# Splitting GpSimd's low-part subtraction of a weight tile into instructions of two blocks

## The chip, the cores and the metric

The kernel runs on one core of one Trainium2 chip. The metric is device microseconds of one execution; the median of three runs of the kernel before is 2798.6 us (2798.35 to 2800.89). The engines are named as the profile names them: PE (TensorE matmul), PEld (TensorE weight load), DVE (VectorE), ACT (ScalarE), POOL (GpSimd), SP (SyncE, which here only issues DMAs).

## The reference, cut to what matters

The reference is a two-layer network over 512 prompt tokens and 8 sequences of 4 new tokens each, together 544 columns. Each layer normalises, multiplies by a wide input matrix, runs three token mixers (a gated delta rule, a retention, an attention over keys selected by an indexer), gates and adds their outputs, and ends with a convolved, gated feed-forward part:

```
z  = rms(x) @ w_in                                  # 1024 rows, all input projections side by side
br = einsum(stack(o_a, o_b, o_c), w_branch)         # three 512 x 1024 matrices
h  = x + (sum_n sigmoid(gate_n) * br_n) @ w_o
a  = causal_conv(rms(h) @ w_up)                     # 1024 x 5632
y  = h + (silu(a_gate) * a_val) @ w_down            # 2816 x 1024
```

All of it is float32. What the change concerns is only how the weight matrices are made ready for these products.

## The kernel before, in words

Every dense product is done in three passes of a reduced-precision matmul. A weight w is split into a high part `w_hi` (w rounded to the matmul's type) and a low part `w_lo = w - w_hi`, the activations likewise into `uhi` and `ulo`, and PE adds up `w_hi*uhi + w_hi*ulo + w_lo*uhi` (`both_halves`, L962 to L967; `mm3`, L957 to L960, for the gate columns that are worked off in small steps between other work).

A weight tile is 128 output columns of one matrix: 128 partitions by n_k blocks of 128 elements. n_k is 8 (1024 elements a partition) for `w_in`, `w_o` and `w_up`, 4 (512) for `w_branch`, and 6 or 5 (768, 640) for the two tiles into which a column of `w_down` is cut. There are 358 tiles in the two layers. A tile goes through three engines:

- A unit of two tiles is loaded from memory into one of three raw buffers (`w_raw`). The load is issued by ACT (`load_unit`, L698) when POOL is done with the last tile of the unit three places earlier.
- ACT rounds it into one of three `w_hi` buffers (`prep`, L1623 to L1635; every ACT instruction stands under L1615 in the profile). It waits until PE has used the tile three places earlier.
- POOL subtracts, `w_lo = w_raw - w_hi`, in one instruction (`weights`, L916 to L921), and raises the counter `w_lo`. Beside that POOL only makes half of the activations' low parts (L926, L932), 544 elements wide.
- PE waits for the counter at the start of the tile (L971 in `dense_tile`, L989, L1590).

The order of each engine's work is written out by hand, and each engine runs its own list in order. DVE does the rest of the elementwise work, and the places that the prediction steps through are these lines of it: the rotary, the convolutions (L2533, L2536; L2849, L2851, L2854) and the product behind them (L2859, L2863); the masking of keys by sequence in the retention (L2436, for the matmul at L1212); the bias on attention logits (L2482) and the normaliser (L2497) that the transposing matmul at L1289 takes; the inversion of small triangles (L2652, L2655); the mixing of the branches (L2794 multiplies the gate with PE's result and frees PE's bank, L2797 adds, L2781 makes a low part) and the sum of squares after it (L2823, for the matmul at L1016). L2260, L2830 and their kin scale the activations at the start of a layer and of its feed-forward part.

Of the kernel before, what the change touches and what calls it, by code (L numbers as in the profile page):

```python
# [22 lines left out]
F32 = mybir.dt.float32  # L23
F32R = mybir.dt.float32r
I32 = mybir.dt.int32
ALU = mybir.AluOpType
# [539 lines left out]
def layer_program(g, layer):  # L566
# [5 lines left out]
    w_hi, w_lo = always("w_hi_made"), always("w_lo_made")  # L572
# [55 lines left out]
    raw, hi, lo = g.w_raw, g.w_hi, g.w_lo  # L628
# [10 lines left out]
    def raw_of(l, u):  # L639

        return (l * len(UNITS) + UIDX[u]) % NRAW
# [38 lines left out]
    def unit_size(u):  # L680
        return 1024 if u.startswith('br') else FH * P if u.startswith('down') else 2048

    def tile_of(t):

        l, u, i = t
        x = raw[raw_of(l, u)]
        if u.startswith('down'):
            return x[:, 0:FH * P].rearrange("p (k n) -> p k n", n=P)[:, UP_K:FH] if i \
                else x[:, 0:UP_K * P].rearrange("p (k n) -> p k n", n=P)
        x = x[:, 0:unit_size(u)].rearrange("p (k n) -> p k n", n=256)  # L690
        return x[:, :, i * P:i * P + P]

    def split_view(bufs, t):

        n_k, n = tile_of(t).shape[1:]
        return bufs[number(*t) % NSPLIT][:, 0:n_k * n].rearrange("p (k n) -> p k n", n=n)
# [216 lines left out]
    @g.block.gpsimd  # L913
    def _(po):

        def weights(u, i):  # L916

            t = T(u, i)
            po.wait_ge(w_hi.sem, w_hi.at(t))
            po.tensor_tensor(split_view(lo, t), tile_of(t), split_view(hi, t).bitcast(F32), ALU.subtract).then_inc(  # L920
                w_lo.sem, w_lo.next(t))  # L921

        def input_rest(k):

            po.wait_ge(act_out.sem, act_out.at(('uh', k)))
            po.tensor_tensor(g.ulo[:, k, :], ux[:, k, :], g.uhi[:, k, :].bitcast(F32), ALU.subtract).then_inc(  # L926
                pool_out.sem, pool_out.next(('u', k)))

        def hidden_rest(k):

            po.wait_ge(act_out.sem, act_out.at(('hh', k)))
            po.tensor_tensor(g.ulo[:, k, :], g.h_gain[:, k, :], g.uhi[:, k, :].bitcast(F32), ALU.subtract).then_inc(  # L932
                pool_out.sem, pool_out.next(('hn', k)))

        weights(*TILES[0])
        if layer == 0:
            input_rest(1)
            input_rest(3)
            weights(*TILES[1])
            input_rest(5)  # L940
            input_rest(7)
            weights(*TILES[2])
        else:
            weights(*TILES[1])
            weights(*TILES[2])
            for k in range(1, KD, 2):
                input_rest(k)
        for t in TILES[3:]:
            weights(*t)
            if t == ('up0_1', 0):  # L950
                for k in range(1, KD, 2):
                    hidden_rest(k)
# [2072 lines left out]
```

## Time and profile before

| what | value |
|---|---|
| median of the runs | 2798.6 us |
| span of the profiled execution | 2807.6 us |
| PE busy | 2630.4 us, 94% |
| DVE busy | 1485.1 us, 53% |
| ACT busy | 1132.2 us, 40% |
| POOL busy | 825.5 us, 29% (803.8 us of it in the 358 subtractions of L920) |

The profiled execution has no time of its own beside its span from the first to the last instruction, which is 9.0 us above the median of the runs. Durations and positions are of that one execution. A row's idle time is that of its engine just before the instruction; what follows the arrow is the instruction that ended the wait. In the chain of waits a number is the time that the chain spends in an instruction, counted from the end of what came before. PE's instructions are pipelined, so their durations overlap.

### The profile page before, as it was taken

The page shows a single profiled execution, that of the slowest core. Times are in us where ns is not written, and L with a number is a line of the kernel's source. Part 1 is how long each engine was busy: PE and PEld are TensorE (multiplying, and loading weights), DVE is VectorE, ACT ScalarE, POOL GpSimd, SP SyncE. Part 2 cuts the span into 40 slices and gives each one's busy share as a digit, 9 for nine tenths or more (in the row PEclk, how much of TensorE's full clock was granted, in tenths as well). Part 3 has the DMA queues.
Part 4 walks back from the last instruction along what each step waited for, and adds up shares of the span by engine and source line. Part 5 has one row for each costly group of instructions (what it writes and reads, how often), then busy time and mean ns, then how long its engine had stood idle before and what let it go on. Part 6 is the DMA issues. An engine that isn't in the chain of part 4 may idle for free.

```text
span 2807.6 us, 53041 instructions
## 1 busy us (share of the span) xinstructions
PE 2630.4 (94%) x21242; PEld 2446.9 (87%) x21242; DVE 1485.1 (53%) x2221; ACT 1132.2 (40%) x2221; POOL 825.5 (29%) x378
## 2 busy tenths in 40 slices
PE   6999989997999989999979999999799898999999
PEld 5888978787989989999978889887798798999998
DVE  4496757642325756346336847674423366561662
ACT  4532444441224445345444324445222253552553
POOL 2231312221112434444333213122211143444442
PEclk8999999999998999999989989999999798999999
DMA  6333225446635422332333233353565463224222
GB/s 195 90 105 95 92 92 171 127 154 175 211 94 190 149 73 81 84 99 77 103 87 91 68 87 107 113 171 98 177 197 158 129 217 91 66 72 112 79 74 75
DMA packets 386595, 331.98 MB, mean 118 GB/s; under 512 B 54462, under 2 KB 326560, under 8 KB 385838
## 3 DMA queue, kind: packets, MB, share of 16 engines
q10 hardware_dynamic: 261076, 186.25, 22.2%
q1 hardware_dynamic: 125274, 142.34, 16.9%
q8 instruction: 169, 2.77, 0.4%
q14 instruction: 76, 0.62, 0.1%
HBM read 283.46 MB, written 45.07 MB: 117 GB/s over the span
## 4 chain that ended last, share of the span: by engine, by line
PE 78%; DVE 12%; ACT 4%; DMA 3%; issue 2%; SPq 1%; POOL 0%; ACTq 0%; DVEq 0%
PE big L966 52%; PE aux L1036 4%; PE big L958 3%; PE big L960 3%; PE big L959 2%; DVE mx L2291 2%; PE aux L1323 2%; DVE sel L2293 1%; PE big L1382 1%; PE aux L1545 1%; DMA r_sin<-in_state_ret 1%; PE aux L1468 1%; PE aux L1448 1%; DVE s_pT L2293 1%; PE big L1300 1%
## 5 line engine op out<-in xcount | busy, mean ns | idle before, releaser
L920 POOL TENSOR_TENSOR w_lo<-w_raw,w_hi 128x1024 fp32r<-128x1024 f32 (+3 forms) x358 | 803.8, 2245 | 1911.3 <-ACT w_hi L1615 1911.3
L966 PE MATMUL big<-uhi,w_hi 128*128 128x272 f32 x3168 | 698.3, 302 | 41.5 <-DVE ulo L2264 16.4
L966 PE MATMUL big<-uhi,w_lo 128*128 128x272 f32 x3168 | 665.7, 292 | 0.0
L966 PE MATMUL big<-ulo,w_hi 128*128 128x272 f32 x3168 | 663.2, 291 | 0.0
L966 PEld LDWEIGHTS big<-uhi,w_hi 128*128 128x128 f32 x3168 | 506.0, 192 | 101.6 <-issue 73.8
L966 PEld LDWEIGHTS big<-ulo,w_hi 128*128 128x128 f32 x3168 | 507.5, 192 | 0.0
L966 PEld LDWEIGHTS big<-uhi,w_lo 128*128 128x128 f32 x3168 | 505.3, 193 | 0.0
L1615 ACT ACTIVATE w_hi<-w_raw 128x1024 fp32r<-128x1024 f32 (+3 forms) x358 | 341.8, 955 | 269.8 <-PE big L966 210.6
L958 PE MATMUL big<-uhi,w_hi 128*128 128x272 f32 x768 | 245.0, 319 | 1.8 <-ACT gate_out L1615 1.8
L960 PE MATMUL big<-uhi,w_lo 128*128 128x272 f32 x768 | 226.7, 295 | 0.0
L959 PE MATMUL big<-ulo,w_hi 128*128 128x272 f32 x768 | 226.2, 295 | 0.0
L958 PEld LDWEIGHTS big<-uhi,w_hi 128*128 128x128 f32 x768 | 150.3, 196 | 20.1 <-issue 18.9
L959 PEld LDWEIGHTS big<-ulo,w_hi 128*128 128x128 f32 x768 | 150.7, 196 | 0.6
L960 PEld LDWEIGHTS big<-uhi,w_lo 128*128 128x128 f32 x768 | 150.0, 195 | 0.0
L966 PE MATMUL big<-hhi,w_hi 128*128 128x272 f32 x704 | 147.6, 291 | 1.2 <-DVE hlo L2867 1.1
L966 PE MATMUL big<-hhi,w_lo 128*128 128x272 f32 x704 | 145.8, 289 | 0.0
L966 PE MATMUL big<-hlo,w_hi 128*128 128x272 f32 x704 | 145.8, 289 | 0.0
L1615 ACT ACTIVATE f_pad<-big 128x272 f32<-128x272 f32 (+2 forms) x264 | 85.7, 325 | 110.3 <-PE big L966 103.5
L2849 DVE TENSOR_SCALAR f_conv<-f_pad,par 128x560 f32<-128x560 f32 x88 | 45.0, 512 | 154.6 <-ACT f_pad L1615 154.6
L2873 DVE TENSOR_TENSOR x<-x,big 128x544 f32<-128x544 f32 x32 | 23.1, 722 | 191.5 <-PE big L966 191.5
L966 PEld LDWEIGHTS big<-hhi,w_hi 128*128 128x128 f32 x704 | 110.8, 189 | 2.4 <-DVE hlo L2867 2.1
L966 PEld LDWEIGHTS big<-hhi,w_lo 128*128 128x128 f32 x704 | 111.0, 189 | 0.0
(389 smaller groups left out, 3999.8 us busy)
## 6 DMA issues: line engine op xcount, KB each, us to landing
w_raw<-in_w_in ACTq DMA_DIRECT2D x68, 1024.0 KB, 5.7
w_raw<-in_w_up ACTq DMA_DIRECT2D x88, 512.0 KB, 5.1
kpage<-in_cache_k SPq DMA_DIRECT2D x128, 256.0 KB, 2.7
w_raw<-in_w_down ACTq DMA_DIRECT2D x32, 704.0 KB, 4.6
d_conv<-in_cache_v SPq DMA_DIRECT2D x64, 256.0 KB, 3.0
d_pad<-in_cache_v SPq DMA_DIRECT2D x64, 256.0 KB, 3.2
scratch_g<-gate_out ACTq DMA_DIRECT2D x48, 272.0 KB, 2.6
sig<-scratch_g SPq DMA_DIRECT2D x48, 272.0 KB, 3.4
```

The source lines that it names most:

```text
L920: po.tensor_tensor(split_view(lo, t), tile_of(t), split_view(hi, t).bitcast(F32), ALU.subtract).then_inc(w_lo.sem, w_lo.next(t))
L958: pe.matmul(out, wh, xh, start=start, stop=False)
L959: pe.matmul(out, wh, xl, start=False, stop=False)
L960: return pe.matmul(out, wl, xh, start=False, stop=stop)
L966: mm = pe.matmul(out[:, half, 0:HT], w, x[:, half * HT:half * HT + HT], start=first, stop=last)
L1036: mm = pe.transpose(x[0:m, i * pitch:i * pitch + n], s, ident[0:n, 0:n])
L1300: mm = pe.matmul(PJ[0].ap[:, 0, h * P:h * P + P], g.vtok[:, t, h * P:h * P + P], g.probT[j % 2][:, t * P:t * P + P], start=(t == 0), stop= ...
L1323: mm = pe.matmul(bank.ap[h * NS:h * NS + NS, c0:c0 + P], g.s_q[:, h, b * NS:b * NS + NS], g.kT[i % 2][:, h * P:h * P + P], start=(b == 0 a ...
L1615: return ac.activation(out, in_, f, **kw)
L2291: ve.max(mx, sc).then_inc(vec_steps.sem, vec_steps.next())
L2293: ve.match_replace(sc, mx, sc, TAKEN).then_inc(vec_steps.sem, vec_steps.next())
L2849: ts(y, src[:, 0:SW - 2], par('f0', t), None, ALU.mult).then_inc(vec_steps.sem, vec_steps.next())
```

## The change

The one instruction of `weights` becomes a loop over pairs of blocks: two blocks of 128 elements each, 256 elements a partition. A tile of 1024 elements takes four instructions, one of 768 or 640 three (the last of a 640 tile has one block), one of 512 two. Only the last of a tile raises the counter. The other instructions, buffers and waits stay.

```diff
             t = T(u, i)
             po.wait_ge(w_hi.sem, w_hi.at(t))
-            po.tensor_tensor(split_view(lo, t), tile_of(t), split_view(hi, t).bitcast(F32), ALU.subtract).then_inc(
-                w_lo.sem, w_lo.next(t))
+            low, high, whole = split_view(lo, t), split_view(hi, t), tile_of(t)
+            n_k = whole.shape[1]
+            for k in range(0, n_k, 2):
+                ks = slice(k, min(k + 2, n_k))
+                part = po.tensor_tensor(low[:, ks], whole[:, ks], high[:, ks].bitcast(F32), ALU.subtract)
+            part.then_inc(w_lo.sem, w_lo.next(t))
```

## Rows read from the trace of the kernel before

**Rows 1.** Page, part 4: shares of the chain of waits by engine.
```profile
PE 78%; DVE 12%; ACT 4%; DMA 3%; issue 2%; SPq 1%; POOL 0%; ACTq 0%; DVEq 0%
```

**Rows 2.** Groups by line and form, POOL: count, busy us, mean ns, idle before.
```profile
L920 POOL TENSOR_TENSOR w_lo<-w_raw,w_hi 128x1024 fp32r<-128x1024 f32 x246 | 627.8, 2552 | 1565.7 <-ACT w_hi L1615 1565.7
L920 POOL TENSOR_TENSOR w_lo<-w_raw,w_hi 128x512 fp32r<-128x512 f32 x48 | 65.3, 1360 | 176.4 <-ACT w_hi L1615 176.4
...
L932 POOL TENSOR_TENSOR ulo<-h_gain,uhi 128x544 fp32r<-128x544 f32 x8 | 10.8, 1349 | 26.6 <-ACT uhi L1615 26.6
```

**Rows 3.** Single lines of DVE: ns least/median/most, first and last start.
```profile
L2867 DVE TENSOR_TENSOR hlo<-f_act,hhi x44: 724/726/728, 1027.3 to 2730.3; 128x544 fp32r<-128x544 f32 x44
...
L2436 DVE TENSOR_SCALAR rswap<-r_kd,consts x8: 473/476/2109, 249.4 to 1654.7; 32x512 f32<-32x512 f32 x8
...
L2482 DVE TENSOR_TENSOR logit<-logit,bias_near x32: 292/425/1874, 355.2 to 1780.0; 128x256 f32<-128x256 f32 x24, 128x128 f32<-128x128 f32 x8
```

**Rows 4.** Chain of waits, whole span: start us, us, what.
```profile
32.32 2.48 DVE xtok L2248
...
872.14 63.49 PE big L966 x504
...
2726.07 2.41 DVE f_conv L2854
```

**Rows 5.** Timeline of POOL, start of layer 0: start us, us, engine, line.
```profile
43.76 1.36 POOL L926 TENSOR_TENSOR ulo<-xtok,uhi 128x544 fp32r<-128x544 f32 x1 [2.11 <-ACT uhi L1615]
45.08 2.83 POOL L920 TENSOR_TENSOR w_lo<-w_raw,w_hi 128x1024 fp32r<-128x1024 f32 x1
```

**Rows 6.** Chain of waits, the same stretch.
```profile
43.79 1.93 DVE xtok L2260
...
45.74 2.77 DVE xtok L2260
```

**Rows 7.** Timeline of DVE, end of the branch products of layer 0.
```profile
933.84 2.92 DVE L2797 TENSOR_TENSOR m<-m,sig 128x544 f32<-128x544 f32 x1
936.88 2.88 DVE L2781 TENSOR_TENSOR ulo<-m,uhi 128x544 fp32r<-128x544 f32 x1
939.80 0.72 DVE L2794 TENSOR_TENSOR sig<-sig,big 128x544 f32<-128x544 f32 x1
```

**Rows 8.** Timeline of POOL, the same stretch.
```profile
933.78 2.41 POOL L920 TENSOR_TENSOR w_lo<-w_raw,w_hi 128x1024 fp32r<-128x1024 f32 x1 [2.15 <-ACT w_hi L1615]
936.79 2.39 POOL L920 TENSOR_TENSOR w_lo<-w_raw,w_hi 128x1024 fp32r<-128x1024 f32 x1 [0.60 <-ACT w_hi L1615]
```

**Rows 9.** Timeline of PE, the same stretch: first matmuls of the output product.
```profile
940.62 0.48 PE L966 MATMUL big<-uhi,w_hi 128*128 128x272 f32 x2 [1.99 <-issue]
```

**Rows 10.** Stretches: us, busy us (count) of PE, PEld, DVE, ACT, POOL; clock; DMA.
```profile
942.00:945.20 3.20, 3.20 (x16) 3.20 (x16) 2.93 (x4) 0.66 (x1) 0.18 (x1) 0.50 0.50 167
```

**Rows 11.** Timelines of POOL, DVE, ACT and PE, first attention step of layer 0.
```profile
354.58 2.36 POOL L920 TENSOR_TENSOR w_lo<-w_raw,w_hi 128x1024 fp32r<-128x1024 f32 x1 [4.06 <-ACT w_hi L1615]
...
355.24 1.85 DVE L2482 TENSOR_TENSOR logit<-logit,bias_near 128x128 f32<-128x128 f32 x1
...
355.98 0.63 ACT L1615 ACTIVATE s_v<-vtok 32x512 f32<-32x512 f32 x1
...
359.05 0.76 PE L1289 MATMUL aux<-norm,prob 128*128 128x128 f32 x2 [2.54 <-DVE norm L2497]
```

**Rows 12.** Timelines of POOL and DVE, and PE's waits, before the feed-forward part.
```profile
991.72 2.34 POOL L920 TENSOR_TENSOR w_lo<-w_raw,w_hi 128x1024 fp32r<-128x1024 f32 x1 [3.59 <-ACT w_hi L1615]
...
992.48 2.17 DVE L2823 TENSOR_TENSOR f_conv<-f_conv,f_pad 128x544 f32<-128x544 f32 x1 [1.15 <-ACT f_pad L1615]
...
PE big L1016 <- DVE f_conv L2823: 4.3, 1, 4.3
```

**Rows 13.** Timelines of DVE and PE, sample part of the retention, layer 0.
```profile
249.36 2.11 DVE L2436 TENSOR_SCALAR rswap<-r_kd,consts 32x512 f32<-32x512 f32 x1
...
251.52 1.20 PE L1212 MATMUL aux<-r_v,rswap 32*128 32x128 f32 x8 [0.35 <-DVE rswap L2436]
```

## The prediction, made before the changed kernel ran

> **What bounds the kernel now.** I read the page's chain of waits first. PE holds 78% of it, DVE 12%, POOL nothing [rows 1], so POOL's own 804 us cannot be what a change to L920 moves directly. Next I read the groups of POOL. All the idle time before the whole tiles, 1565.7 us, ended with ACT's high part [rows 2]: POOL always waits for its work. A longer subtraction is thus covered, if PE's need comes late enough. It does. A tile's buffers come free when PE has used the tile three places earlier, so between that moment and PE's need lie two whole tiles. The shortest are those of the branch products: 24 matmuls at 63.49/504 = 0.126 us, 3.0 us each [rows 4]. Two of them give 6.0 us, in which ACT's rounding and POOL's 1.36 us have to fit.
>
> Then I looked at the 12% of DVE, and here the reader should compare forms. L2867 takes 0.73 us in all 44 cases; L2436 takes 0.47 us as a rule and 2.11 at most; L2482 0.29 or 0.43 and 1.87 at most [rows 3]. A long one always lies beside a POOL instruction, and ends its own free duration after POOL has read its operands: L2482 at 355.24 ends at 357.09, so it did its 0.29 us of work from 356.80, 2.22 us after POOL's start; L2823 at 992.48, with 0.73 us for this width [rows 3], worked from 993.92, 2.20 us after POOL's start [rows 11, 12]. DVE sits out POOL's instruction. The chain has 33 such DVE instructions, from L2248 at 32.32 to L2854 at 2726.07 [rows 4]. Their length less the same form's free length adds up to 50.9 us; 14.1 us of it (12 cases) are beside the 544-wide instructions of L926 and L932, which stay, and 36.8 us (21 cases) beside L920. That is the most that the chain itself offers.
>
> **The change part by part.** *Cost on POOL.* No row has 256 elements. Above, a piece cannot take longer than the 1.36 us of 512 elements; below, not less than a quarter of 2.36 us, 0.59 [rows 2, 11]. A line through 544 (1.35) and 1024 (2.36) gives 2.10 ns an element and 0.75 us for 256; I take that, since both neighbours lie on it. Back to back the next starts 0.04 us before the last record's end (43.76 + 1.36 against 45.08 [rows 5]), so four pieces make 2.88 us, 0.5 more than now (at the ends 2.3 and 5.3). Hidden, for the reason above; without that cover it would be 0.5 us a tile, 246 times.
>
> *How long DVE waits for a piece.* Beside the 544-wide instruction DVE worked from 43.79 + 1.93 - 0.73 = 44.99, 1.23 us after POOL's start [rows 5, 6]. With 2.2 us at 1024 the line gives 0.65 at 256. I take 0.6; the ends are 0 and 1.2.
>
> *Does DVE get in between two pieces?* The same rows show it. POOL's L926 and the L920 behind it stood back to back, DVE had been waiting since 43.79, and it worked from 44.99, before L920's record began at 45.08. L920 then took 2.83 us in place of 2.36 because it waited for DVE, and the next DVE instruction, arriving 0.02 us after the last, lost to it: 45.74 + 2.77 - 0.73 = 47.78, a hold of 2.06 us from 45.72 [rows 5, 6]. So the two take turns. That splits the 21 cases in two kinds.
>
> *Dense places (15 of 21).* Where DVE goes on with short instructions of the same kind (L2248 at the start, L2652, L2854 with L2859 behind it, L2533), each piece stops one of them: 0.6 + 3 x 2.06/4 = 2.1 us of stops against 2.2 in one. I take 0.13 us a case, 2.0 us in all. At the upper price of a piece they would lose up to 2 us each.
>
> *Single places.* Attention, first step: DVE arrives 0.66 us after POOL's start, so it passes at once or behind one piece, 1.0 to 1.55 us earlier. PE had been idle for 2.54 us [rows 11]. ACT's exponential comes only after its copy ends at 356.61, and the normaliser after that, so I take 1.0, twice (two layers): 2.0 us. Sum of squares: DVE arrives at 0.76, meets the second piece and waits about 0.5 in place of 1.44; PE waits 4.3 us for it [rows 12]: 0.9, twice, 1.8 us. Retention: the chain shows a stall of 1.64 us, but PE was idle for only 0.35 us of it [rows 13], so the in-order PE gives 0.35, twice: 0.7 us.
>
> *A place that the chain hides.* At 933.84 and 936.88 DVE lost 2.19 and 2.15 us to two tiles [rows 7, 8], and only then freed PE's bank with L2794 at 939.80. PE started the output product at 940.62 after 1.99 us idle; the profile calls it issue [rows 9], but the start follows L2794's end, 940.52. With waits of 0.6 and 0.5 us L2794 comes near 936.4, before PE's bank is needed at 938.6. The tile's later blocks still wait for ACT, which is held at its next load until POOL has done the second tile, so I take 1.8 of the 2.0, twice: 3.6 us.
>
> Sum: 2.0 + 2.0 + 1.8 + 0.7 + 3.6 = 10.1 us. Of the profiled 2807.6 us that leaves 2797.5; the runs' median lies 9.0 us lower, so I forecast 2798.6 - 10.1 = 2788.5 us.
>
> **A rule that speaks against it.** Rows 5 and 6 show DVE entering between two POOL instructions. The Trainium skill, GPSIMD Engine Reference, section 2.1 (Instruction dispatch), says that consecutive Pool instructions are no barrier between its eight cores: a core starts the next as soon as it has done its share of the last. By that there could be no moment in which nobody reads, and the first rival below would hold. The trace has only this one place on its chain to set against it, and there the wait ended with the first instruction.
>
> **The rivals.** *The port is kept over all four pieces: slower.* For it: the records overlap by 0.04 us. Against it: rows 5 and 6. Price: each of 21 stalls grows by the 0.5 us that a tile gets longer, 10.5 us, and the hidden place by 0.5 twice: 2798.6 + 11.5 = 2810 us. It decides as soon as DVE cannot enter between pieces, whatever else holds; a piece at its upper price does much the same through the dense places.
>
> *The gain is swallowed: within 0.2%.* The single places hang on PE's idle times, and behind each stands another chain (ACT's copies in attention, ACT's held load in the mix). If the hidden place gives 0.5 a layer, attention 0.5, and the dense places nothing, 1 + 1 + 1.8 + 0.7 = 4.5 us remain, less what a piece costs above 0.6: 2796 us. For it: retention, where 1.64 on the chain were 0.35 at PE.
>
> *More comes with it: the clock.* After the idle 1.99 us the granted clock fell to 0.50, 1.2 GHz, from 942.0 to 945.2, and PE did 16 matmuls there, which take 2.0 us at 0.126 [rows 10, 4]. If PE is no longer idle before, 1.2 us return, in two layers 2.4; if the same holds in attention, after its longer idle time, again 2.4. With 1.0 us more from attention: 2783 us. Against it: PE still waits for something at both places.
>
> **How the numbers follow.** This kernel's measurement tells about 0.2%, 5.6 us, from no change. I give my forecast 0.45, the clock on top 0.17, the swallowed gain 0.25, the kept port or dear pieces 0.13. The first two are faster by more than 5.6 us: 0.62. The third is the same: 0.25. The fourth slower: 0.13. The range reaches from 2775 (the clock's case with as much again from stalls that I set at nothing) to 2802, which leaves out most of the slower case.
>
> **What would show it.** L920 should have 984 + 96 + 96 + 96 = 1272 records near 0.75 us (a 640 tile's third is shorter), and POOL be busy 100 to 200 us longer without PE's waits for it growing. L2797, L2482 and L2823 should top out near 1.3 us in place of 2.9, 1.9 and 2.4; PE's idle 1.99 us before the output product and 2.54 in attention should shrink to under 0.7 and about 1.5. L926 and L932 should stop DVE as before. I am wrong if DVE's longest instructions stay beyond 2 us (the port is kept), if PE begins to wait at L971 or L1590 for `w_lo` (POOL too slow), or if the stalls shrink and the span does not (swallowed).

## The result, and the profile after

| | before | after |
|---|---|---|
| median of the runs, same chip | 2799.6 us (4 runs) | 2780.6 us (4 runs) |
| ratio, 95% interval | | 0.9928, 0.9910 to 0.9946 |
| span of the profiled execution | 2807.6 us | 2781.7 us |
| PE busy, and the rest of the span | 2630.4, 177.2 us | 2617.6, 164.1 us |

The change saves 20 us by the ratio (15 to 25), 19 by the medians; the forecast was 10.1. A second measurement, below, gave 0.9924 (0.9912 to 0.9937). The profiled spans differ by 25.9 us, more than the medians: the one profile of before is of a long execution. One run is left out of all ratios: one of the twelve of `e_mix` (below) took 4188 us at a granted clock of 0.553, where the others had 0.958 to 0.962.

The last row of the table is the one to read first. In 25.9 us the first term is 12.8 us of PE's *busy* time, although PE does the same 21242 matmuls; the other 13.1 us are idle time that went. Part of both is chance, as the controls below show.

Page after, parts 1 and 4: busy time of each engine, shares of the chain of waits.
```profile
PE 2617.6 (94%) x21242; PEld 2434.6 (88%) x21242; DVE 1377.2 (50%) x2221; ACT 1131.8 (41%) x2221; POOL 1041.8 (37%) x1292
...
PE 78%; DVE 11%; ACT 4%; DMA 3%; issue 2%; POOL 1%; SPq 1%; ACTq 0%; DVEq 0%
```
POOL is busy 216 us longer and DVE 108 us shorter. DVE's instructions are the same 2221, so the 108 us were waiting inside them.

Groups of POOL by form, after, against [rows 2]: count, busy us, mean ns, idle before.
```profile
L924 POOL TENSOR_TENSOR w_lo<-w_raw,w_hi 128x256 fp32r<-128x256 f32 x1240 | 1005.9, 840 | 1680.3 <-ACT w_hi L1619 1680.3
L924 POOL TENSOR_TENSOR w_lo<-w_raw,w_hi 128x128 fp32r<-128x128 f32 x32 | 14.8, 461 | 0.0
```
1240 and 32 are the 1272 pieces that were expected (L920 is L924 now, and later lines have moved by four too). All of POOL's idle time before the pieces still ends with ACT's high part.

Single lines of DVE, after, against [rows 3]: ns least/median/most, first and last start.
```profile
L2871 DVE TENSOR_TENSOR hlo<-f_act,hhi x44: 724/1067/1082, 1014.0 to 2704.4; 128x544 fp32r<-128x544 f32 x44
...
L2440 DVE TENSOR_SCALAR rswap<-r_kd,consts x8: 474/475/476, 246.4 to 1634.4; 32x512 f32<-32x512 f32 x8
...
L2486 DVE TENSOR_TENSOR logit<-logit,bias_near x32: 291/425/745, 349.2 to 1756.7; 128x256 f32<-128x256 f32 x24, 128x128 f32<-128x128 f32 x8
...
L2801 DVE TENSOR_TENSOR m<-m,sig x32: 724/1128/1184, 885.3 to 2298.3; 128x544 f32<-128x544 f32 x32
L2785 DVE TENSOR_TENSOR ulo<-m,uhi x16: 757/1066/1167, 913.6 to 2303.2; 128x544 fp32r<-128x544 f32 x16
```
Compare the third number with the first. The long stops are gone: 1874 ns at most became 745 in the logits, 2109 became 476 in the retention, 2.92 us became 1.18 in the mix [rows 3, 7]. The first line shows the price: the low parts of the hidden activations never met POOL before (724 to 728; none lies beside a tile), and now most of them take 1067, a stop of 0.34 us, because POOL is longer at work (27 of the 44 lie beside a piece).

The end of the branch products of layer 0, after, against [rows 7 to 9]: timelines of POOL, DVE, ACT and PE.
```profile
924.60 7.30 POOL L924 TENSOR_TENSOR w_lo<-w_raw,w_hi 128x256 fp32r<-128x256 f32 x7 [1.52 <-ACT w_hi L1619]
...
930.35 0.96 DVE L2801 TENSOR_TENSOR m<-m,sig 128x544 f32<-128x544 f32 x1
933.81 1.93 DVE L2785 TENSOR_TENSOR ulo<-m,uhi 128x544 fp32r<-128x544 f32 x2 [2.50 <-ACT uhi L1619]
...
932.62 0.38 ACTq L710 DMA_DIRECT2D w_raw<-in_w_o  x1
933.05 1.35 ACT L1619 ACTIVATE uhi<-m 128x544 fp32r<-128x544 f32 x2 [2.49 <-POOL w_lo L924]
...
934.72 0.49 PE L970 MATMUL big<-uhi,w_hi 128*128 128x272 f32 x2 [0.76 <-DVE ulo L2785]
```
PE's idle 1.99 us became 0.76 (1.45 in layer 1), and its releaser has changed. It waits for a low part of the activations, which waits for ACT's high part, and ACT had sat for 2.49 us at the load of the next unit, until POOL was through. DVE had gone on at once; now POOL is what is late, at 1.04 us for each contended piece.

### The profile page after: what moved, and what is told of

It is laid out like the page before. It is cut to its first block, busy times and chain, and to the rows that moved or that the text cites. A ratio compares the mean times of both kernels' runs of the same rounds, so it can differ in the third digit from the quotient of the medians.

```text
span 2781.7 us, 53955 instructions
## 1 busy us (share of the span) xinstructions
PE 2617.6 (94%) x21242; PEld 2434.6 (88%) x21242; DVE 1377.2 (50%) x2221; ACT 1131.8 (41%) x2221; POOL 1041.8 (37%) x1292
## 4 chain that ended last, share of the span: by engine, by line
PE 78%; DVE 11%; ACT 4%; DMA 3%; issue 2%; POOL 1%; SPq 1%; ACTq 0%; DVEq 0%
PE big L970 52%; PE aux L1040 4%; PE big L962 3%; PE big L964 3%; PE big L963 2%; DVE mx L2295 2%; PE aux L1327 2%; DVE sel L2297 1%; PE big L1386 1%; PE aux L1549 1%; PE aux L1472 1%; POOL w_lo L924 1%; PE aux L1452 1%; DVE s_pT L2297 1%; DMA d_pad<-in_cache_v 1%
## 5 line engine op out<-in xcount | busy, mean ns | idle before, releaser
L924 POOL TENSOR_TENSOR w_lo<-w_raw,w_hi 128x256 fp32r<-128x256 f32 x1272 | 1019.3, 831 | 1680.3 <-ACT w_hi L1619 1680.3
L962 PEld LDWEIGHTS big<-uhi,w_hi 128*128 128x128 f32 x768 | 148.2, 193 | 20.2 <-issue 18.8
L970 PEld LDWEIGHTS big<-hlo,w_hi 128*128 128x128 f32 x704 | 110.7, 189 | 0.0
```

Source lines behind the costliest of these rows:

```text
L924: part = po.tensor_tensor(low[:, ks], whole[:, ks], high[:, ks].bitcast(F32), ALU.subtract)
L962: pe.matmul(out, wh, xh, start=start, stop=False)
L970: mm = pe.matmul(out[:, half, 0:HT], w, x[:, half * HT:half * HT + HT], start=first, stop=last)
```

## The experiments

Each kernel is timed in five rounds beside the kernel before, whose median was 2800.7, 2801.0 and 2801.6 us in the three groups. Gains are worked from the ratio of the runs, times 2800 us, with the 95% interval. Beside each stands the part of the span in which PE was idle (span less PE busy of the page). What that sum can tell, and what not, follows the first three runs.

| kernel | gain, us | PE busy | PE idle |
|---|---|---|---|
| before | | 2630.4 | 177.2 |
| `e_in`: pairs for w_in alone | 11.8 (8.1 to 15.1) | 2620.5 | 173.3 |
| `e_mix`: for w_branch, w_o alone | 5.0 (2.2 to 7.8) | 2622.6 | 173.8 |
| `e_ffn`: for w_up, w_down alone | 3.6 (1.4 to 6.2) | 2618.9 | 171.4 |
| the change | 20.2 (15.1 to 25.2) | 2617.6 | 164.1 |
| `e_same`: the change again | 21.3 (17.6 to 24.6) | 2612.9 | 164.1 |
| `e_half`: four blocks a piece | 12.9 (9.5 to 16.2) | 2610.1 | 168.1 |
| `e_one`: one block a piece | 22.7 (19.3 to 26.3) | 2606.4 | 163.8 |
| `e_rest`: activations' parts in halves too | 21.6 (17.9 to 25.5) | 2612.8 | 165.8 |
| `e_load`: every load held back | 7.8 (4.8 to 10.6) | 2628.8 | 165.1 |
| `e_lmix`: loads held back from w_branch to w_up | 28.0 (23.2 to 32.8) | 2613.6 | 160.3 |
| `e_lmix_whole`: the same, whole tiles | 0.3 (-2.5 to 3.1) | 2619.7 | 175.5 |
| `e_lmix_two`: `e_lmix`, single blocks but in the mix | 26.6 (22.1 to 31.1) | 2613.4 | 159.5 |

**Which tiles give the gain.** One line decides which tiles are cut (here `e_in`; `e_mix` and `e_ffn` name the others):
```
-            for k in range(0, n_k, 2):
-                ks = slice(k, min(k + 2, n_k))
+            step = n_k if u.startswith(('br', 'wo', 'up', 'down')) else 2
+            for k in range(0, n_k, step):
+                ks = slice(k, min(k + step, n_k))
```


> Pairs of blocks only for the tiles of w_in (up to the end of the third mixer); w_branch, w_o, w_up and w_down keep one instruction a tile. Theory A (the forecast's terms with their sizes: start and selection 1.3, attention 2.0, retention 0.7): about 4 us faster than before. Theory B (the dense selection of the indexer and the returned half-clock stretches behind retention and attention carry the surplus; PE's starts in the changed kernel run ahead by 9.0 us at 834 us and gain about 9.6 more in layer 1's same part, of which some 6 belong to a dip and DMA waits that only the one profile of before may have had): 11 to 14 us faster.

> Pairs of blocks only for the tiles of w_branch and w_o. Theory A (the hidden place at the end of the branch products is worth 1.8 us a layer, and the stalls of L2823 stay or go with the tile beside them): 3.6 us faster. Theory B (by the trace of the changed kernel ACT is then held at its load until GpSimd is through with the second tile: 2.6 us in layer 0, 0.4 in layer 1): 3.0 us faster. PE's idle time before the output product 0.8 in layer 0 and 1.5 in layer 1, against 1.99 before. Swallowed: 0 to 1 us. Everything before 830 us is the kernel before, so its profile also shows again how long the half clock near 1655 us lasts there (13.7 us in the one profile of before).

> Pairs of blocks only for the tiles of w_up and w_down. Theory A (sum of squares 0.9 twice, the few dense places of the feed-forward part 0.5): 2.3 us faster. Theory B (PE's starts gain 2.8 us from 990 to 1410 us and 1.5 in layer 1): 4.3 us faster. The three parts of theory B add up to about 20 us, which the whole change gave; if they add up to clearly less, the parts help one another.

Measured: 11.8, 5.0 and 3.6 us, together 20.4; the whole gives 20.2 and 21.3 (18 to 22 were expected of the second measurement if the parts are independent). So the parts add up, within intervals of some 3 us each. The idle times of the table add up too: 3.9, 3.4 and 5.8 us less, together 13.1, which is what the whole change took away (177.2 to 164.1). But that is chance. Of the 5.8 us of `e_ffn` 3.6 went in the two layers' input parts, up to the branch products, where `e_ffn` has the code of before. A better measure is PE's idle time in front of one and the same matmul, against the executions that have the code of before there. Added up over the places that the change reaches, waits for other engines fell by 6.6 us in `e_in`, 1.4 in `e_mix` and 2.5 in `e_ffn`, about 10 of the 20 us. The rest, some 5 us of it in `e_in`, would have to be matmuls at a higher clock; the one profile of `e_in`, of the slowest of its runs, does not show them. For w_in theory B's 11 to 14 us were measured, and theory A's 4 lie outside the interval. The mix agrees with A and with B within its interval. In the feed-forward part the interval holds both; the waits have A's size (2.3).

The three kernels are controls for one another, and they correct the reading of the one profile of before. `e_mix` has the kernel before up to the mix. Layer 1's retention, the same code in both; columns as in [rows 10].
```profile
1650.00:1670.00 20.00, 17.96 (x105) 15.38 (x103) 6.75 (x22) 3.19 (x6) 3.54 (x2) 0.66 0.40 112
```
The same stretch in `e_mix`, where nothing was changed up to there:
```profile
1640.00:1660.00 20.00, 18.62 (x147) 16.34 (x146) 7.13 (x22) 5.49 (x8) 4.74 (x2) 0.91 0.55 159
```
105 matmuls against 147 in 20 us, at a granted clock of 0.66 against 0.91. So that stretch at the lower level (1.2 GHz) belonged to the execution, and the half of the profiled 25.9 us that is PE's busy time is partly chance: `e_lmix_whole`, which the runs can't tell from before, was busy for 2619.7 us. The other half is too. PE's waits for the states that the retention loads, over the whole span (us in total, times, longest), in before and in `e_mix`, the same code again:
```profile
PE aux L1201 <- DMA r_sin<-in_state_ret: 3.5, 3, 1.9
```
```profile
PE aux L1206 <- DMA r_sin<-in_state_ret: 0.7, 3, 0.3
```
In `e_lmix_whole` they are 0.3 us. Waits for other engines do repeat: the one in attention is 2.54 or 2.55 us in before, `e_mix`, `e_ffn` and `e_lmix_whole`, and 1.44 to 1.46 in the two profiles of the change, `e_in` and `e_lmix`.

**The size of a piece.** `e_half` has `for k in range(0, n_k, 4)`, `e_one` has steps of 1.

> Pieces of four blocks: two instructions for a tile of 8, 6 or 5 blocks, one for 4. A piece of 512 elements holds DVE about 1.2 us as the 544-wide one does (2.2 for a whole tile, 0.6 for two blocks). Theory A (the gain grows with the hold taken away, (2.2-1.2)/(2.2-0.6) of 19 us): 12 us faster. Theory B (what counts is that DVE gets in at all and the first wait is under what PE has to spare): as the whole change, 18 us faster or more, since GpSimd is less late. Theory C (only a short hold helps, two long ones stop two DVE instructions as long as one did): under 5 us.

> One block an instruction, eight for a whole tile. The 32 single blocks of the changed kernel took 0.46 us each, and a piece of two blocks, 0.73 us long, stopped DVE for 0.34 to 0.44 us (191 of 277 stalls), one of four blocks, 1.3 long, for 0.8 to 1.0: so a stop is the piece less 0.35 us, about 0.1 us for one block. Theory A (DVE's stops are all that counts): their sum falls from 110 us to under 50, and the kernel is 2 to 5 us faster than the changed one, 22 to 25 us faster than before. Theory B (GpSimd comes too late: eight pieces are 3.4 us, and beside dense DVE work each also waits some 0.5 us for a DVE instruction, 7.4 us a tile against PE's 6.1 us): PE begins to wait for w_lo in the output product and the feed-forward part, and most of the gain is given back: 0 to 12 us faster than before.

Measured: 12.9 and 22.7 us. The group of POOL in `e_half`:
```profile
L925 POOL TENSOR_TENSOR w_lo<-w_raw,w_hi 128x512 fp32r<-128x512 f32 x604 | 849.4, 1423 | 1801.5 <-ACT w_hi L1620 1801.5
```
In `e_one` the group of POOL, a line of DVE, and PE's waits for POOL (total us, times, longest):
```profile
L925 POOL TENSOR_TENSOR w_lo<-w_raw,w_hi 128x128 fp32r<-128x128 f32 x2512 | 1234.3, 526 | 1461.9 <-ACT w_hi L1620 1461.6
```
```profile
L2872 DVE TENSOR_TENSOR hlo<-f_act,hhi x44: 725/937/948, 1013.4 to 2692.4; 128x544 fp32r<-128x544 f32 x44
```
```profile
PE big L971 <- POOL w_lo L925: 0.7, 2, 0.3
```
`e_half` came out at theory A's 12 us, and its interval leaves out B and C: the gain grows as the stop gets shorter. It does not do so alike at every place. With halves PE's wait in attention falls from 2.54 to 1.77 us (1.45 with pairs), but the one in the indexer's selection, shown further below, stays at 3.68 of 3.74. In `e_one` a stop is 0.21 us (937 less 725) against 0.34, and DVE is busy 55 us less than in the changed kernel, but that is worth 1.4 us at the most likely, which lies within the intervals, and 0.3 us of idle time. DVE's waiting was nearly used up as a source of gain. GpSimd's lateness, theory B, is there (1234.3 us busy, two waits of PE for `w_lo`) and hardly costs.

**What stands behind the stops of the 544-wide instructions.** `e_rest` puts these in halves as well (L936 likewise):
```
+            for ts in (slice(0, HT), slice(HT, NT)):
+                part = po.tensor_tensor(g.ulo[:, k, ts], ux[:, k, ts], g.uhi[:, k, ts].bitcast(F32), ALU.subtract)
```


> The changed kernel, and the activations' low parts on GpSimd (544 wide) in two instructions of 272 each as well. On the changed kernel's chain about 14 of the 28.5 us of DVE stops are beside those, 1.17 us each. Theory A (a stop is the piece less 0.35 us: 0.43 us twice instead of 1.2 once): a dozen stops shrink by 0.3 to 0.7, 4 to 8 us faster than the changed kernel, 24 to 28 faster than before. Theory B (there PE waits for GpSimd's own result, the low part of the last block at the layer's start, and two pieces with a DVE instruction in between make it 0.5 us later each): no gain or 1 to 3 us lost, 16 to 20 us faster than before.

21.6 us against 21.3: no gain that the runs can tell, as theory B had it, but the interval holds the lower end of A's 24 to 28 too. DVE's line of the feed-forward start in the changed kernel, then POOL's group and the same line in `e_rest`:
```profile
L2834 DVE TENSOR_TENSOR h_gain<-h_gain,f_act x16: 724/726/1906, 985.1 to 2367.4; 128x544 f32<-128x544 f32 x16
```
```profile
L938 POOL TENSOR_TENSOR ulo<-h_gain,uhi 128x272 fp32r<-128x272 f32 x16 | 16.4, 1043 | 13.6 <-ACT uhi L1621 13.6
```
```profile
L2836 DVE TENSOR_TENSOR h_gain<-h_gain,f_act x16: 724/1171/1319, 985.6 to 2365.0; 128x544 f32<-128x544 f32 x16
```
The longest fell from 1.91 to 1.32 us, but the median rose from 0.73 to 1.17: stops of 1.18 us in six of 16 have become stops of some 0.45 to 0.6 in ten. PE gained by it all the same. Its waits at the start of layer 0's feed-forward part in the changed kernel, then in `e_rest`:
```profile
PE big L970 <- DVE ulo L2839: 6.7, 4, 4.1
PE big L970 <- POOL ulo L936: 1.0, 3, 0.3
```
```profile
PE big L972 <- DVE ulo L2841: 4.1, 1, 4.1
PE big L972 <- POOL ulo L938: 1.2, 3, 0.8
```
7.7 us became 5.3; in layer 1 7.0 became 5.5. That is the least of A's 4 to 8 us, at this place alone. PE's idle time in all rose, since `e_rest` waited 3.5 us for the retention's states, where the changed kernel waited 0.3 and 0.9. Whether the edit saves time stays open.

**ACT's held load.** In `e_load` ACT issues a unit's load ahead of its next rounding:
```
+            late_load(n - 1)
             if n >= NSPLIT:
                 ac.wait_ge(*last_use(every[n - NSPLIT]))
...
-            if n and before[2] == last_tile(before[1]):
-                load_unit(ac, before[0] * len(UNITS) + UIDX[before[1]] + NRAW)
```


> The changed kernel, but ACT issues the load of a unit ahead of its next rounding instead of right behind the rounding of the tile that follows, so it does not sit waiting for GpSimd between two activations. Theory A (in the changed kernel GpSimd's lateness of 2.5 to 2.8 us on ACT at the end of the branch products keeps PE idle for 0.8 and 1.5 us before the output product and stretches its first blocks): PE's idle time there falls under 0.6 us, and it is 2 to 5 us faster than the changed kernel, 21 to 25 us faster than before. Theory B (the load now comes three to six us later and the rounding waits for it, or ACT's table load and the next chain take the place of the wait): no gain or a loss, 14 to 20 us faster than before.

7.8 us, a loss of some 13 against the changed kernel, more than either theory allowed. The idle time before the output product did go, in both layers. The loss is elsewhere: against `e_same` PE's starts fall back by 6 and 9 us in the two layers' retention, and by 4 us each in the gated delta rule. In the retention ACT's next rounding, and with it the load, comes 17 us later. The load in the changed kernel (`e_same`), and in `e_load` with the matmul that waits:
```profile
243.64 0.37 ACTq L710 DMA_DIRECT2D w_raw<-in_w_in  x1
```
```profile
260.36 0.39 ACTq L710 DMA_DIRECT2D w_raw<-in_w_in  x1
...
269.50 0.66 PE L1205 MATMUL aux<-r_sin,r_sq 128*32 128x128 f32 x8 [3.40 <-DMA r_sin<-in_state_ret]
```
The load now runs beside the retention's state transfers, PE waits 3.40 us for a state (3.22 in layer 1), and then works at the lower level of its clock (0.66 us for eight matmuls that took 0.43 in `e_same`). So the load was held back only where it had gained: `held_back(n)` is true for tiles of w_branch, w_o and w_up, and the load of the others stays behind the rounding.

> The changed kernel, with ACT's load issued ahead of the next rounding only behind tiles of w_branch, w_o and w_up; the loads of w_in and w_down stay where they were. Held back everywhere it cost 14 us against the changed kernel, in the retention (loads that land among the state transfers) and the first mixer, while from 834 to 990 us and from 2215 to 2375 us its PE starts gained 1.6 + 1.3 and 3.0 + 1.3 us. Theory A (those gains belong to ACT no longer waiting for GpSimd between the branch products and the output product): 4 to 7 us faster than the changed kernel, 24 to 28 us faster than before; PE's idle time before the output product is gone. Theory B (the gains were only time that PE had lost before and caught up): as the changed kernel, 18 to 21 us.

> The kernel before with whole tiles on GpSimd, and only the load held back behind tiles of w_branch, w_o and w_up. Theory A (in the kernel before PE's start of the output product follows DVE's L2794, which two whole tiles delayed; ACT's wait for GpSimd was 0.6 us there and not the last to end): 0 to 1.5 us faster than before, PE's idle 1.99 us stays. Theory B (ACT's held load was the limit there too, and the splitting only happened to shift it): 4 us faster or more and the idle time shrinks to under 1 us.

> The candidate for the best: single blocks for w_in, w_up and w_down, pairs for w_branch and w_o (with single blocks PE waited 0.35 us for w_lo before it), and the load held back as in the run above. If the steps add up (single blocks 2 to 3 us, the load 4 to 6): 26 to 30 us faster than before. If GpSimd's late tiles undo it: 20 us, as the changed kernel.

28.0 us, theory A; without the split 0.3 us, theory A again. ACT's high parts at the end of the mix in `e_lmix`:
```profile
931.21 0.64 ACT L1619 ACTIVATE uhi<-m 128x544 fp32r<-128x544 f32 x1
932.21 0.66 ACT L1619 ACTIVATE uhi<-m 128x544 fp32r<-128x544 f32 x1 [0.35 <-DVEq L2819]
```
and the first matmuls of the output product in `e_lmix_whole`:
```profile
935.02 0.49 PE L966 MATMUL big<-uhi,w_hi 128*128 128x272 f32 x2 [1.98 <-issue]
```
With both edits ACT waits 0.35 us where it waited 2.49, and PE has no idle time there any more. With whole tiles the idle 1.98 us stay: DVE's stops were the limit, and ACT's hold lay behind them. `e_lmix` has the largest gain by the ratios: 7 us over the changed kernel, and 3 to 5 by the medians (2775.7 against 2778.8 and 2780.6). The intervals still overlap, and by the median `e_one` (2775.3) is as fast, so that step in time is likely and not shown. What is shown is PE's idle time from the branch products to the sum of squares: 9.3 us in the two layers became 5.4. Single blocks on top (`e_lmix_two`, 26.6) add nothing that can be told.

## Why the prediction was right in kind and half the size

The range held, and the gain was twice the forecast. The steps in their order, then the terms; waits are PE's idle times in front of the same matmuls in the traces of before and after.

*GpSimd's time is not what bounds.* Right for the weights: PE never waits for `w_lo`. POOL got 216 us longer where 100 to 200 were named; an undisturbed piece is 0.73 us, as the line gave (0.75), but some 230 pieces wait for DVE and take 1.2. PE does wait longer for the other thing that POOL makes, the low part of the activations at a layer's start. Over the whole span, before and after:
```profile
PE big L966 <- POOL ulo L926: 0.7, 2, 0.3
```
```profile
PE big L970 <- POOL ulo L930: 3.2, 3, 2.5
```

*DVE gets in between pieces, and the two take turns.* Right. Had DVE been kept out over all four pieces, stops over 2 us would have stayed; L2827's, the longest of those forecast, is now 0.53 us (1.26 less 0.73). The 544-wide instructions stop DVE as before (L2834, 1.91 us at most). The Trainium skill's rule (GPSIMD Engine Reference, section 2.1) is not contradicted in what it says of the cores, but what I drew from it, no moment for DVE, did not come.

*A stop of 0.6 us at first and 0.52 in turn.* Too long. Of 277 stops in the changed kernel some 190 lie between 0.3 and 0.5 us; L2871's is 0.34. Four pieces in turn stop DVE for 1.4 to 1.6 us, not 2.1.

*Dense places, 2.0 us in 15 cases: the wrong step.* The working gives 2.2 - 2.1, under 0.1 us a case and some 1 us in all; for the 0.13 that I took it has no row. And I took it that each piece stops one more DVE instruction. Two things were wrong in that, the stop's length and what comes behind. One of the 15 cases is in the indexer's selection. The kernel before, DVE's timeline, and PE's, which waits for the end of DVE's list:
```profile
184.22 2.37 DVE L2319 TENSOR_TENSOR sel<-sel,consts 128x128 f32<-128x128 f32 x1
186.62 0.23 DVE L2350 TENSOR_SCALAR s_pT<-relu_s,small 32x32 f32<-32x32 f32 x1
186.89 0.79 DVE L2353 SCALAR_TENSOR_TENSOR s_pT<-relu_s,small,s_pT 32x32 f32<-32x32 f32 x3
187.71 0.18 DVE L2355 TENSOR_TENSOR s_pT<-s_pT,consts 32x32 f32<-32x32 f32 x1
187.92 1.25 DVE L2291 MAX8 mx<-s_pT 32x8 f32<-32x1056 f32 x1
...
207.90 0.61 PE L1183 MATMUL aux<-r_qd,r_S 128*128 128x128 f32 x2 [3.74 <-DVEq L2414]
```
The same after:
```profile
182.06 0.29 DVE L2323 TENSOR_TENSOR sel<-sel,consts 128x128 f32<-128x128 f32 x1
...
182.65 1.58 DVE L2357 SCALAR_TENSOR_TENSOR s_pT<-relu_s,small,s_pT 32x32 f32<-32x32 f32 x3
184.27 0.66 DVE L2359 TENSOR_TENSOR s_pT<-s_pT,consts 32x32 f32<-32x32 f32 x1
184.97 1.25 DVE L2295 MAX8 mx<-s_pT 32x8 f32<-32x1056 f32 x1
...
204.95 0.49 PE L1187 MATMUL aux<-r_qd,r_S 128*128 128x128 f32 x2 [2.01 <-DVEq L2418]
```
L2319 lost 2.08 us to a tile. After, the pieces stop L2357 and L2359 for 0.8 and 0.5 us, and the last one lies beside MAX8, which loses nothing. It never does: all 64 of that width take 1.24 to 1.25 us before, and 15 of them lie beside a POOL instruction.
```profile
L2291 DVE MAX8 mx<-s_pT x64: 1241/1249/1250, 187.9 to 1895.4; 32x8 f32<-32x1056 f32 x64
```
The Trainium skill, SBUF — State Buffer, section "Who interferes with whom", says that a DVE instruction with at most one input in this memory, outside its two-port modes, does not meet GpSimd, and one with two does; these rows agree. One input alone does not spare an instruction: L2436, a TENSOR_SCALAR, was stopped [rows 3]. I had looked at what a stop costs the instruction and not at which instructions can be stopped. Over the 15 cases, the stopped instruction and those that started in the 2.6 us behind the stop, DVE's excess over free durations fell by some 9 us by the two traces, not 2.0. PE got half of that: 2.9 us in the selection (1.73 here, in layer 1 from 3.85 to 2.69), 0.5 at the layers' starts and 1.3 behind the convolutions, 4.6 in all. 1.3 us were lost at places that my sum hasn't got, most of it at the feed-forward starts, where part is scatter. The rotary product, ahead of it in the same DVE list and not on the chain, got faster as well, and may have given the part of the 1.73 us that these rows do not. Groups of DVE from 58 to 208 us, before and then after:
```profile
L2378 DVE TENSOR_TENSOR rqk<-rqk,rswap 128x544 f32<-128x544 f32 x8 | 9.9, 1242 | 0.3
```
```profile
L2382 DVE TENSOR_TENSOR rqk<-rqk,rswap 128x544 f32<-128x544 f32 x8 | 6.6, 826 | 0.3
```

*Single places, 2.0 + 1.8 + 0.7 us.* Right: 2.2, 1.9 and 0.7. Attention, sum of squares and retention after, timelines of DVE and PE, and PE's wait, against [rows 11 to 13]:
```profile
349.16 0.29 DVE L2486 TENSOR_TENSOR logit<-logit,bias_near 128x128 f32<-128x128 f32 x1
...
351.86 0.46 PE L1293 MATMUL aux<-norm,prob 128*128 128x128 f32 x2 [1.45 <-DVE norm L2501]
...
980.95 1.22 DVE L2827 TENSOR_TENSOR f_conv<-f_conv,f_pad 128x544 f32<-128x544 f32 x1 [1.15 <-ACT f_pad L1619]
...
248.14 1.04 PE L1216 MATMUL aux<-r_v,rswap 32*128 32x128 f32 x7
```
```profile
PE big L1020 <- DVE f_conv L2827: 6.7, 2, 3.4
```
PE's idle time in attention is 1.45 us (2.54 less the 1.0 forecast, 1.5), and before the sum of squares 3.4 (4.3 less 0.9); in the retention PE does not wait.

*The hidden place, 1.8 us a layer: right in mechanism, too large.* PE's idle time fell by 1.23 and 0.54 us, and 0.2 us a layer came back a few matmuls later: 1.4 us in place of 3.6. It was to shrink to under 0.7 us and is 0.76 and 1.45. The load that I named as what is late next took the rest, and `e_lmix` gave it back. By the runs the mix alone gave 5.0 us (2.2 to 7.8), an interval that holds the 3.6; the clock came with it in layer 0.

*The clock, the rival at 2783 us: the term that my sum put at nothing.* It came on top of the forecast, not in its place. The 16 matmuls behind the output product's start ran at half clock before [rows 10]; the stretch after:
```profile
936.00:938.50 2.50, 2.50 (x21) 2.50 (x22) 0.72 (x1) 1.58 (x2) 0.77 (x2) 1.00 0.38 126
```
Full clock, 2.4 GHz, after an idle time of 0.76 us in place of 1.99. `e_ffn`, `e_in` and `e_lmix_whole`, where the mix has whole tiles, still have the half clock there; all nine profiles with pieces in the mix have not. That is shown for layer 0. In layer 1, after 1.45 us idle, the changed kernel's clock still fell.

Over the whole kernel the runs tell it better than one profile. The 56 runs of before beside the experiments had a mean granted clock of 0.956 to 0.959, the nine of the change 0.962 to 0.965. With two levels, 0.5 and 1, the means (0.958 and 0.963) stand for some 30 us less at the lower one. The two stretches give the price: 16 matmuls took 3.20 us there, and at 21 in 2.50 us take 1.90 at the higher. That makes about 12 us, an estimate from these numbers. What the waits leave of the 20 us is 10 to 12. The rival had priced 4.8, at two places. Which other places give the rest stays open, since the lower level comes and goes between executions of the same code (above).

In sum: the waits came to 9.5 us where 10.1 were forecast, and that closeness is luck. The hidden place gave 2.2 us less than its term and the dense places 2.6 more; 4.8 came from the single places, and 1.3 were lost where nothing was forecast. The other 3.6 of the 13.1 us of idle time are waits for DMAs and scatter of the one execution of before. The second half of the gain is the clock, which I had put into a rival of its own with 0.17.

## What to carry to other kernels

Where two engines stop each other, as DVE and POOL do here, an instruction should be no longer than the other engine can wait. Cutting it cost POOL 216 us, which its waiting hid; what it cost elsewhere, a wait of PE for the activations' low part and one of ACT at its load, was small against the gain. To price such a cut, list behind each stop which instructions can be stopped at all: beside MAX8 a piece passes unnoticed. And look for who waits on the engine that got slower: here the place of the load issues in ACT's list kept 3.9 us of PE's idle time that moving them took away. Price the clock with the waits: here it gave about as much.

## What the runs showed of the hardware

- A stop of DVE is shorter than POOL's undisturbed record by a similar amount at every size: in turn 0.21 us of 0.46 (128 elements), 0.34 to 0.44 of 0.73 (256), 0.8 to 1.0 of 1.3 (512), 2.06 of 2.36 (1024). The difference is 0.25 to 0.5 us for each instruction, so short instructions stop DVE less in sum.
- Most of PE's waits for other engines repeat to some 0.05 us between executions where the code is the same (those at the layers' and feed-forward starts scatter by up to 0.6); its waits for DMAs and its time at the lower clock do not. The two profiles of the change have the same idle time in sum (164.1 us), but by chance: up to layer 0's branch products it is 73.8 and 72.6 us, in the same part of layer 1 52.5 and 53.6. So what an edit does to waits is read wait by wait, and what it does to the clock from many runs.
